# Attention: two turned tiles of probabilities ahead of each step's score row on TensorE, and their remainders ahead of the row's minima on VectorE

**Profiler page.** One profiled execution on the slowest core, in us unless ns is written; L12 is line 12 of the kernel. 1 busy time (PEld: TensorE's weight loads), 2 busy tenths in 40 slices (PEclk: granted clock), 3 DMA queues, 4 the chain that ended last, 5 costly groups with the idle time before them and its releaser, 6 DMA issues. The chain is left out here.

```text
span 2345.7 us, 32911 instructions
## 1 busy us (share of the span) xinstructions
PE 2204.9 (94%) x11601; PEld 1823.9 (78%) x11601; DVE 1044.2 (45%) x1866; ACT 903.9 (39%) x1676; POOL 301.8 (13%) x200
## 2 busy tenths in 40 slices
PE   6999999989997999999978889999999998999998
PEld 5888888768776888888866767778888777778886
DVE  6111000010004544444536647777777776564652
ACT  7221111010013444444434325565666666453441
POOL 1222215031301111111100000000000014200000
PEclk9999999999998999999989989999999999999999
DMA  5222132131212322333238774333113326574751
GB/s 181 86 69 76 59 86 77 45 142 55 90 54 85 93 86 89 98 98 94 84 133 272 244 226 113 70 70 72 38 40 72 72 80 204 179 221 131 210 152 64
DMA packets 217763, 258.65 MB, mean 110 GB/s; under 512 B 39792, under 2 KB 138512, under 8 KB 215184
## 3 DMA queue, kind: packets, MB, share of 16 engines
q1 hardware_dynamic: 192720, 210.32, 31.9%
q10 hardware_dynamic: 23808, 43.03, 4.9%
q0 software_dynamic: 1152, 4.19, 0.5%
HBM read 159.41 MB, written 98.07 MB: 110 GB/s over the span
## 5 line engine op out<-in xcount | busy, mean ns | idle before, releaser
L74 PE MATMUL bankD<-hT_hi,shared_w_hi 128*128 128x512 f32 x512 | 212.4, 415 | 11.5 <-POOLq L830 11.5
L74 PE MATMUL bankA<-hT_hi,shared_w_hi 128*128 128x512 f32 x544 | 213.3, 392 | 0.0
L75 PE MATMUL bankA<-hT_lo,shared_w_hi 128*128 128x512 f32 x544 | 212.1, 390 | 0.0
L76 PE MATMUL bankA<-hT_hi,shared_w_lo 128*128 128x512 f32 x544 | 212.1, 390 | 0.0
L76 PE MATMUL bankD<-hT_hi,shared_w_lo 128*128 128x512 f32 x512 | 201.7, 394 | 0.0
L75 PE MATMUL bankD<-hT_lo,shared_w_hi 128*128 128x512 f32 x512 | 200.9, 392 | 0.0
L1791 DVE TENSOR_REDUCE small_chunk_min<-scores 128x1 f32<-128x512 f32 (+2 forms) x320 | 181.4, 606 | 39.8 <-PE scores L76 20.4
L1811 ACT ACTIVATE probs<-scores,small_least 128x1024 f32<-128x1024 f32 (+2 forms) x192 | 167.3, 871 | 12.8 <-DVE small_least L1798 11.6
L74 PE MATMUL bankA<-wt_hi,hT_hi 128*128 128x512 f32 x384 | 152.7, 398 | 13.2 <-DVE shared_v_raw L485 7.7
L75 PE MATMUL bankA<-wt_lo,hT_hi 128*128 128x512 f32 x384 | 150.7, 393 | 0.0
L76 PE MATMUL bankA<-wt_hi,hT_lo 128*128 128x512 f32 x384 | 150.6, 392 | 0.0
(11 more groups left out here) (250 smaller groups left out, 4592.5 us busy)
## 6 DMA issues: line engine op xcount, KB each, us to landing
projT<-stage ACTq DMA_DIRECT2D x68, 256.0 KB, 2.4
shared_w_raw<-in_w_in_dram SPq DMA_DIRECT2D x32, 512.0 KB, 4.4
projT<-d_stage ACTq DMA_DIRECT2D x64, 256.0 KB, 2.4
e_l_in<-projT SPq DMA_DIRECT2D x64, 256.0 KB, 5.0
gateTok<-stage ACTq DMA_DIRECT2D x32, 256.0 KB, 2.0
shared_w_lo<-hgTok SPq DMA_DIRECT2D x16, 512.0 KB, 3.4
knT<-b_out SPq DMA_DIRECT2D x32, 256.0 KB, 3.4
vTok<-b_out SPq DMA_DIRECT2D x32, 256.0 KB, 3.0
```

The source lines that it names most:

```text
L74: pe.matmul(out, a_hi, b_hi, start=first, stop=False)
L75: pe.matmul(out, a_hi, b_lo, start=False, stop=False)
L76: return pe.matmul(out, a_lo, b_hi, start=False, stop=last)
```

**Starting point.**

- time before: 2347.9 us (2346.69 to 2352.19)
- the profiled execution: 2347.51 us, span 2345.7 us
- mean granted clock of TensorE: 0.976
- busy: TensorE: 2204.9 us (94%)
- busy: VectorE: 1044.2 us (45%)
- busy: ScalarE: 903.9 us (39%)
- idle of TensorE with a named wait, 1421 to 1952 us: 28.9 us
- TensorE, VectorE, ScalarE busy from 1500 to 1600 us: 95.08, 73.52, 62.42 us

**Task.**

```python
def one_block(args):
    qi, qc = args
    sc = jnp.einsum('bhqd,bhkd->bhqk', qi, k).astype(jnp.float32) * scale
    mask = key_chunk[None, :] <= qc[:, None]
    sc = jnp.where(mask, sc, -jnp.inf)
    p = jax.nn.softmax(sc, axis=-1).astype(v.dtype)
    return jnp.einsum('bhqk,bhkd->bhqd', p, v)
```

**Patch.** Two of the functions named `head` are reordered. On TensorE the values of the block that is done and the first `AHEAD = 2` turns of the step now come before the step's score row; on VectorE the remainders of the step's first two tiles come before the row's minima. ScalarE's order is as it was, and so are all operations and waits.

```diff
             def head(h, more):
                 for step, (i, tiles, done, o_block) in enumerate(STEPS):
+                    for tile in tiles[:AHEAD]:
+                        lo_part(h, tile)
                     if i is not None and (more or i >= LED):
                         minima(dve, h + 1 if i < LED else h, i)
-                    for tile in tiles:
+                    for tile in tiles[AHEAD:]:
                         lo_part(h, tile)
                     if done is not None:
                         inverse(h, done)
...
                         for tile in before:
                             values(h, tile, u)
                         before = []
+                    for tile in before:
+                        if tile[0] == done:
+                            values(h, tile, u)
+                    for tile in tiles[:AHEAD]:
+                        transposes(h, tile)
                     if i is not None and i >= LED:
                         if i == (NB - 1) * TPB:
                             pe.wait_ge(first_q[NB - 1], 96)
...
                         queries(pe, h + 1, i, 1 - u)
-                    for tile in before:
-                        if tile[0] == done:
-                            values(h, tile, u)
-                    for tile in tiles[:TURN_RING]:
+                    for tile in tiles[AHEAD:TURN_RING]:
                         transposes(h, tile)
```

**Predicted.** TensorE was taken to set attention's pace before, a ScalarE and VectorE loop to lengthen steps after. Growth of 5.2 us seven times and 5.5 us eight times, 80 us, less 8 us idle, gave 2420 us, range 2375 to 2450 us.

**Effect.** Run time went up by 6.3%.

| | before | after |
|---|---|---|
| median | 2347.36 us (2346.69 to 2352.19) | 2496.23 us (2491.53 to 2500.32) |
| ratio | | 1.0627, 95% interval 1.0611 to 1.0644 |
| span of the profiled execution | 2345.7 us | 2498.5 us |
| attention stretch | 1421 to 1959 us: 538 us | 1421 to 2108 us: 687 us |
| TensorE busy in it, granted clock | 505.10 us, 0.98 | 564.78 us, 0.90 |

The change made the kernel 149 us slower, and the attention stretch is 149 us longer. The instruction counts are equal but for one.

A forecast was written before the change was run, and what follows sets the result against it.

The forecast's parts named there:

- The loop: Every attention step: exponential, first rounded half, two remainders, minima, next exponential close a loop; 4.7 us for a two-chunk row.
- The sum of the loop in one step: Two-chunk row: exponential 1.01 plus about 0.1, half 0.60, remainders 1.29, minima 1.71; 4.7 us against 3.09, 1.6 us more.
- The growth of a head: Attention heads: 6.6 us over rows 2 to 8, 7.0 us over rows 10 to 15; 5.2 and 5.5 us after slack.
- slack: Segment's start and turns that start earlier: hide about 1 to 1.5 us of each row group's growth per head.
- Few idle microseconds back: TensorE in attention: few of its 28.9 us idle come off, since the new loop makes it wait elsewhere; 8 us taken.
- TensorE's order: Two turns before the score row can fill 19.0 us of TensorE's waits; if the loop never closes, 2329 us; faster 0.07.

**Why the prediction was right in direction and wrong in size.**

The prediction was 2420 us, 2375 to 2450 us, slower with a chance of 0.89. It was slower, but by 149 us instead of 72 us. In what follows a step is one score row of 128 queries with the turned tiles that are worked on beside it; a turned tile is copied by ScalarE as its rounded half, and VectorE then computes its remainder. The head compared is the one whose row 2 has its exponential at 1599.02 us before and at 1568.10 us after.

**The loop: right, and it is the main cause.** The forecast was that minima behind two remainders close a loop through every step: exponential, rounded half of the next step's first tile on ScalarE, two remainders, minima on VectorE, next exponential. ScalarE takes the halves only after the exponential ahead of them in its program, and VectorE the minima only after the remainders. Before, two engines worked side by side; after, they take turns. ScalarE's waits for the row's least rose from 8.0 to 294.2 us in the attention stretch. VectorE's new order alone, with TensorE's as before, took 2666.88 us. The changed kernel with VectorE's order put back took 2382.46 us, which takes away 114 of the 149 us; with one remainder instead of two ahead of the minima it took 2435.05 us, and the step from row 6 to row 7 fell by 0.59 us, one remainder's time. The Trainium skill, PSUM — Partial Sum Buffer, section "Engine vs sequencer instructions", calls the queues of ScalarE and VectorE strict FIFO; by that rule the loop can't be left by running a ready instruction first, and the trace agrees: ScalarE stands idle 2.21 us ahead of row 6's exponential (1583.36), though the tile for the instruction behind it had been turned since 1580.8 us.

**The sum of the loop in one step: right in its parts, 0.4 us too large.** Predicted for row 7 were 4.7 us against 3.1 us, 1.6 us more; measured from exponential to exponential are 4.41 against 3.23 us, 1.18 us more. The parts come out a little shorter since two remainders start 0.60 us apart, and shown durations overlap.

**The growth of a head: too small, and it is the step that failed.** The sum had excesses of 6.6 us for rows 2 to 8 and 7.0 us for rows 10 to 15, and took 1 to 1.5 us off each as hidden by slack: 5.2 and 5.5 us, 10.7 us per head. The head compared grew by 18.4 us:

| first exponential to first exponential | before | after | more |
|---|---|---|---|
| row 1 to row 8 (1597.40 to 1616.67 us; 1565.55 to 1593.03 us) | 19.27 us | 27.48 us | 8.2 us |
| row 8 to row 9, with two steps without a score row | 9.73 us | 11.48 us | 1.8 us |
| row 9 to row 15 (1626.40 to 1661.03 us; 1604.51 to 1647.57 us) | 34.63 us | 43.06 us | 8.4 us |
| row 15 to the next row 0 | 3.85 us | 3.84 us | 0 |

Of the 7.7 us that the sum lacked in this head, 2.9 us are the slack: no step became shorter by more than 0.01 us, so nothing was given back. Another 3.0 us are excesses estimated too small (row 3 grew by 1.70 us, row 12 by 2.24, row 15 by 1.76), and 1.8 us the passage from row 8 to row 9, for which the sum had nothing. The other heads show the same for rows 2 to 8, 8.2 us in each of the seven; rows 10 to 15 grew by 8.4 us in three heads and by 10.2 to 12.3 us in the other five. Over the kernel that is 57 us in place of 36 us and 79 us in place of 44 us, and the passages behind row 8 add 9 us.

**Few idle microseconds back: wrong in sign.** Taken off were 8 us. TensorE's waits in the attention stretch rose from 28.9 to 121.1 us.

**TensorE's order was taken for free or a gain: wrong for that order alone.** Alone it costs 33 us (2382.46 against 2348.99 us); beside VectorE's new order it is worth 171 us (2496.23 against 2666.88 us), since there the turns would else stand behind score rows that wait for exponentials. There are three banks for turns, so the second turn of a two-tile step needs the bank of the step before's first tile. Its remainder stands behind that step's minima on VectorE. With the turn ahead of the score row, the score row waits too, and with it the next minima: a second loop, 3.48 us in rows 6 to 7 of the kernel with TensorE's new order alone. With one turn ahead alone, VectorE as before, the kernel took 2339.46 us against 2346.81 us, and the loop was gone: rows 6 and 7 were 3.23 us apart, as before. In the changed kernel the remainder of a step's third tile still stands behind the minima, and a turn can still hold up the score row behind it, as ahead of row 12's in the head before the one compared:

```profile
1528.13 0.39 PE L1999 MATMUL turn_rest<-small_ident,probs 128*128 128x128 f32 x2
...
1530.04 0.48 ACT L1911 ACTIVATE pT<-turn_first 128x384 fp32r<-128x384 f32 x1
...
1530.55 0.56 DVE L1945 TENSOR_TENSOR pT<-turn_first,pT 128x384 fp32r<-128x384 f32 x1 [1.65 <-ACT pT L1911]
...
1531.16 0.47 PE L1999 MATMUL turn_first<-small_ident,probs 128*128 128x128 f32 x1 [2.64 <-DVE pT L1945]
...
1531.29 0.77 PE L74 MATMUL scores<-k_sb,q_sb 96*128 96x512 f32 x1
...
1535.81 0.41 PE L1782 MATMUL scores<-small_late_k,small_early_q 128*128 128x128 f32 x1
...
1536.86 1.11 ACT L1811 ACTIVATE probs<-scores,small_least 128x1024 f32<-128x1024 f32 x1 [4.84 <-DVE small_least L1798]
```

TensorE waits 2.64 us with a turn of one block, for the remainder (1530.55) of a tile whose rounded half stands behind an exponential. The four-chunk score row starts only then, though by the kernel's own waits its first chunk, whose bank row 11 doesn't use, could have run before. How much of the 149 us such hold-ups are was not measured: no run had VectorE's new order with one turn ahead.

**The clock: left out.** The prediction had no term for it. In the stretch TensorE was busy 564.78 us after and 505.10 us before with the same matmuls, and the granted clock fell from 0.98 to 0.90. The window of the score row above shows a fall to the lower level (window us, its length, busy us of TensorE, its weight loads, VectorE, ScalarE and GpSimd, granted clock, DMA share, GB/s):

```profile
1531.20:1536.00 4.80, 4.80 (x14) 3.93 (x15) 2.80 (x6) 0.54 (x2) 0.00 (x0) 0.50 0.13 31
```

At 0.50 of full speed, which is 1.2 GHz, that score row took 4.7 us (1531.29 to 1536.02); the kernel before took 2.6 us for it (1638.82 to 1641.37). The minima of its last chunk waited for it. The row 12 exponential came 7.9 us after row 11's, against 5.2 us before: of these 2.7 us the score row's later start is 0.7 us (2.36 us after row 11's exponential instead of 1.64 us), and nearly all the rest is its longer run at the lower clock. The Trainium skill, TensorE: Matmul & The Clock Gate, section "A second HAM failure mode: psum-queue depth-cycling", describes a bf16 kernel in which TensorE idles briefly and often between groups of matmuls and its clock swings between full and half; the trace agrees, with 121.1 us of such waits and a mean of 0.90. In TensorE's time, 92 us more of waits and 60 us more of busy time make up the 149 us to within 3 us. How many of those 60 us would have come back at full clock is open: where the loop of ScalarE and VectorE sets the step, a faster TensorE would only wait longer, and no kernel here had these waits at full clock.

**What to carry to other kernels.**

Before moving an instruction ahead of another in an engine's program, write down for each engine what stands behind what and follow the dependences around: if they come back to the start within one step instead of two, the step can't be shorter than the sum of their times, however idle each engine looks (here 4.41 us instead of 3.23 us). Check the rings of buffers in the same way: moving the producer ahead is free only as far as its buffer was released by something that doesn't itself stand behind the thing moved over, and here, with VectorE's order as before, that was one turn and not two. Take nothing off a loop's excess for slack unless a row shows a step that gets shorter: here none did, and the passage behind row 8 grew as well. Work out each step's excess instead of one and a guess for the others, and allow for what TensorE loses at the lower clock once it waits often.

**What was not expected of the hardware.**

The granted clock of the attention stretch did not follow TensorE's idle time evenly. Before it was 0.98 with 33 us idle. With TensorE's order alone it was 0.98 as well, with 55 us idle; with one remainder instead of two ahead of the minima 0.91, with 76 us idle; in the changed kernel 0.90, with 122 us idle; with VectorE's order alone 0.81, with 207 us idle. In the changed kernel one low stretch (0.50 from 1531.2 to 1536.0 us) stands behind a single wait of 2.64 us, and another (0.60 from 1503 to 1507 us) behind 3 us in which TensorE was busy for 1.67 us, while the stretch of score rows 2 to 6, with single waits of 0.34 to 0.97 us between matmuls, ran at 1.00 (1562 to 1580 us, busy 15.51 us).
